# Two transformer blocks on one core: part of the opening's modulation weights moved from VectorE to TensorE, and filler products beside waits in the opening and in two norms

### Which function is being tuned?

```
sc = silu(c)
mod = sc @ w_ada[i] + b_ada[i]                    # 1024 x 6144 weights, float32
sh_m, sc_m, g_m, sh_f, sc_f, g_f = split(mod, 6)
h = rms_norm(x, norm_mix[i]) * (1 + sc_m) + sh_m
y = attention(h @ w_qkv) @ w_o    in layer 0;   short_conv(h) in layer 1
x = x + g_m * y
h = rms_norm(x, norm_ffn[i]) * (1 + sc_f) + sh_f
x = x + g_f * swiglu(h, w_gate_up[i], w_down[i])
```

### Which lines change?

SP's loads stay. DVE leaves half 6 out and starts chunk 3's accumulator with half 7. PE multiplies half 6 itself, between the transposes of x and the sums of chunk 2; `first_direct` takes the half chunk's number now. POOL's first load into half 6's buffer waits for a new semaphore that PE raises after this product. `keep_busy` is called 12 times ahead of half 3, 8 times ahead of chunk 3's sums, and 20 times instead of 10 behind them. In norm 1, 5 calls stand ahead of `mod_cols` and 10 behind the transposes; in the first norm of layer 1, 16 behind the transposes.

```diff
@@ gpsimd: ada
                 if layer == c0 == 0:
-                    used.n = 5
+                    used.n = 4
+                    pool.wait_ge(ada_direct, 1)
                     chunk(4)
@@ vector: first_ada
-                    if k == 0 and h in (0, 2, 4, 6):
+                    if k == 0 and h in (0, 2, 4, 7):
                         i = dve.tensor_scalar(acc, w, s, None, ALU.mult)
...
             rms_apply()
-            for h in (4, 5, 6, 7):
+            for h in (4, 5, 7):
                 first_ada(h)
@@ tensor
-            def first_direct(c):
-
-                h = 2 * c + 1
+            def first_direct(h):
+
+                c, half = divmod(h, 2)
                 pe.wait_ge(ada_first[h % 6], 32 if h >= 6 else 16)
...
-                        i = pe.matmul(o, first_halves[h][:, k, q * P:(q + 1) * P], scol[:, UK + k:UK + k + 1], **flags)
+                        i = pe.matmul(o, first_halves[h][:, k, q * P:(q + 1) * P], scol[:, UK * half + k:UK * half + k + 1], **flags)
...
             first_sums(0)
-            first_direct(1)
+            keep_busy(12, 0)
+            first_direct(3)
             pe.wait_ge(ada_used, usedd.up())
             first_sums(1)
             pe.wait_ge(xn_ready, xn.up())
             transposes(tv)
+            first_direct(6).then_inc(ada_direct, 1)
             pe.wait_ge(ada_used, usedd.up(2))
             first_sums(2)
-            pe.wait_ge(ada_used, usedd.up(2))
+            keep_busy(8, 0)
+            pe.wait_ge(ada_used, usedd.up())
             first_sums(3).then_inc(mod_sums, 1)
             msum.up()
-            keep_busy(10, 0)
+            keep_busy(20, 0)
             pe.wait_ge(mod_taken, mtk.up())
@@ tensor: norm 1
             pe.wait_ge(ada_used, usedd.up(8))
+            keep_busy(5, 0)
             mod_cols(0, 1, 3)
             turn_halves(0)
+            keep_busy(10, 0)
             pe.wait_ge(mod_taken, mtk.up())
@@ tensor: first norm of layer 1
             mod_cols(1, 0, 3)
             turn_halves(0)
+            keep_busy(16, 0)
             pe.wait_ge(mod_taken, mtk.up(2))
```

More of the change, by code:

```diff
@@ L203, in build @@
         ada_acc = sem("ada_acc")
+        ada_direct = sem("ada_direct")
         sc_ready = sem("sc_ready")
```

### What does the profiler show before the change?

One profiled execution on the slowest core, in us unless ns is written; L12 is line 12 of the kernel. 1 busy time (PEld: TensorE's weight loads), 2 busy tenths in 40 slices (PEclk: granted clock), 3 DMA queues, 4 the chain that ended last, 5 costly groups with the idle time before them and its releaser, 6 DMA issues.

```text
span 1377.8 us, 19404 instructions
## 1 busy us (share of the span) xinstructions
PE 1322.4 (96%) x7424; PEld 1134.9 (82%) x7424; DVE 1041.4 (76%) x1079; ACT 762.5 (55%) x782; POOL 79.0 (6%) x83
## 2 busy tenths in 40 slices
PE   5999999999999899999999999999999989999996
PEld 5988878888899788887999888888889968888884
DVE  7887878888877674554576668899886457889997
ACT  2665533333534534443472557777757565777773
POOL 0000000000100000000000010000011200000000
PEclk9999999999999999999999999999999999999998
DMA  9997589997675575557433346999995511799991
GB/s 357 388 325 237 180 280 306 308 308 267 243 244 187 179 264 185 181 189 247 159 123 114 102 139 225 322 347 343 353 364 183 186 62 62 263 313 345 355 341 61
DMA packets 209485, 331.91 MB, mean 241 GB/s; under 512 B 9520, under 2 KB 146416, under 8 KB 208896
## 3 DMA queue, kind: packets, MB, share of 16 engines
q1 hardware_dynamic: 195824, 278.81, 59.9%
q0 software_dynamic: 13584, 52.03, 11.1%
HBM read 327.66 MB, written 3.15 MB: 240 GB/s over the span
## 4 chain that ended last, share of the span: by engine, by line
PE 85%; DVE 8%; ACT 3%; DMA 3%; issue 1%; POOL 0%; SPq 0%; DVEq 0%; ACTq 0%
PE ps L2388 24%; PE ps L2390 23%; PE ps L2389 23%; DVE w_low L1479 2%; ACT w_high L729 2%; PE ps L2931 2%; PE ps L3169 1%; DMA small<-in_w_ada 1%; PE ps L2488 1%; DMA raw<-in_w_mem_kv 1%; PE ps L2767 1%; PE ps L3065 1%; DVE features L1631 1%; DVE h_low L2252 1%; PE ps L2499 1%
## 5 line engine op out<-in xcount | busy, mean ns | idle before, releaser
L1479 DVE TENSOR_TENSOR w_low<-raw,w_high 128x2048 fp32r<-128x2048 f32 (+1 forms) x254 | 594.0, 2343 | 216.4 <-ACT w_high L729 214.0
L729 ACT ACTIVATE w_high<-raw 128x2048 fp32r<-128x2048 f32 (+1 forms) x254 | 484.3, 1908 | 289.8 <-PE ps L2390 265.9
L2388 PE MATMUL ps<-w_high,h_high 128*128 128x512 f32 (+1 forms) x888 | 349.9, 394 | 8.2 <-DVE h_low L1611 4.0
L2390 PE MATMUL ps<-w_high,h_low 128*128 128x512 f32 (+1 forms) x888 | 343.0, 386 | 0.0
L2389 PE MATMUL ps<-w_low,h_high 128*128 128x512 f32 (+1 forms) x888 | 342.6, 386 | 0.0
L2388 PEld LDWEIGHTS ps<-w_high,h_high 128*128 128x128 f32 x888 | 166.9, 188 | 42.7 <-issue 6.4
L2390 PEld LDWEIGHTS ps<-w_high,h_low 128*128 128x128 f32 x888 | 166.8, 188 | 34.3
L2389 PEld LDWEIGHTS ps<-w_low,h_high 128*128 128x128 f32 x888 | 167.1, 188 | 31.3 <-issue 0.2
L2388 PE MATMUL ps<-h_high,w_high 128*128 128x256 f32 x592 | 172.0, 291 | 2.3 <-DVE h_low L1611 2.3
L2390 PE MATMUL ps<-h_high,w_low 128*128 128x256 f32 x592 | 168.3, 284 | 0.0
L2389 PE MATMUL ps<-h_low,w_high 128*128 128x256 f32 x592 | 168.2, 284 | 0.0
(11 more groups left out here) (394 smaller groups left out, 1399.6 us busy)
## 6 DMA issues: line engine op xcount, KB each, us to landing
raw<-in_w_down SPq DMA_DIRECT2D x124, 512.0 KB, 5.0
raw<-in_w_gate_up SPq DMA_DIRECT2D x88, 512.0 KB, 5.4
scratch<-in_w_ada POOLq DMA_DIRECT2D x40, 1024.0 KB, 5.6
raw<-in_w_gate SPq DMA_DIRECT2D x80, 512.0 KB, 5.0
raw<-in_w_up SPq DMA_DIRECT2D x80, 512.0 KB, 6.1
raw<-in_w_qkv SPq DMA_DIRECT2D x24, 512.0 KB, 16.7
raw<-in_w_o SPq DMA_DIRECT2D x24, 512.0 KB, 4.7
raw<-in_w_in SPq DMA_DIRECT2D x24, 512.0 KB, 5.0
```

The lines of the kernel that those rows point to most:

```text
L729: act.activation(wh[u % SPL][:, :, 0:w], raw[u % RAW][:, :, 0:w], ACT.Copy).then_inc(h_split, 1)
L1479: dve.tensor_tensor(wl[u % SPL][:, :, 0:w], raw[u % RAW][:, :, 0:w], wh[u % SPL][:, :, 0:w].bitcast(F32), ALU.subtract).then_inc(l_split, 1)
L2388: pe.matmul(o, h1, h2, start=start, stop=False, skip_group_check=True)
L2390: return pe.matmul(o, l1, h2, start=False, stop=stop, skip_group_check=True)
```

### How fast was the old version?

| | us |
|---|---|
| median of 3 runs (range) | 1379.62 (1377.52 to 1383.66) |
| the profiled execution | 1379.45 |
| its span | 1377.8 |
| PE busy | 1322.4 (96%) |
| DVE busy | 1041.4 (76%) |
| ACT busy | 762.5 (55%) |
| POOL busy | 79.0 (6%) |

### What did the forecast say?

PE bounds the kernel (busy 96% of the span, 85% of the chain), so a later first product counts one for one; opening +4.6, norm 1 +0.5, layer 1's norm -0.6 make +4.5 on 1379.45: 1384.0 us, range 1377 to 1391.

### What happened to the run time?

The edit hardly moved the run time (+0.47%).

| | median of 15 runs, us | range |
|---|---|---|
| before | 1381.88 | 1377.52 to 1383.66 |
| changed | 1388.50 | 1383.95 to 1391.98 |

The ratio is 1.0047, with a 95% interval of 1.0036 to 1.0058: 6.6 us slower. The median of before over 15 runs lies 2.3 us above the one of three runs that the forecast had (1379.62). The profiled execution of the changed kernel took 1383.95 us, the shortest of its 15; that of before took 1379.45, 2.4 us under its median.

What follows compares the result with a forecast made beforehand.

Steps and rivals of the forecast that it cites:

- chance of 0.6: Whole kernel: chance that the result counts as the same, within 0.5% (6.9 us); slower had 0.35, faster 0.05.
- rival B: Opening: TensorE's clock stays down after half 3, +9.2 us there, 1388.6 us with the norms; chance 0.2.
- the forecast's walk: Opening: fillers raise PE's clock, it falls twice, 40 last fillers decide; first product at 43.5 instead of 38.9 us, +4.6.
- DVE's half chunk: Opening: DVE's saved half 6 is worth nothing, hidden by the landing of w_qkv; uncovered it would gain 1 us.
- Rival A: Opening and norms: the clock stays up once raised, opening 0, not slower, 1378.6 us; chance 0.25.
- The PE transpose and the clock: Opening: the clock comes back after the low transposes ending at 27.3 us, against the skill's rule; half 6 then runs high, 3.5 us.
- POOL's chunk 4: Opening: its load waits for PE's product of half 6, 1 to 5 us later but still in time; costs nothing.
- Norm 1: Norm 1's fillers: +1.4 us if the clock falls, -0.3 if it doesn't; mean taken, +0.5.
- the first of my two cases: Norm 1: the clock falls at 158.4 us all the same, last 9 of 32 sums and six transposes low, +1.4 us.
- Layer 1's norm: First norm of layer 1: 32 filler records cost +1.1 us, the avoided clock fall behind 363 us gives -1.7; -0.6 together.

Runs made afterwards that it cites:

- e3: Changed kernel without any of its new fillers, so only half 6 moved to PE, ten filler calls at the opening's end: ratio 1.0029 to before.
- e1: Changed kernel without the fillers of the two norms, so the opening's changes only: ratio 1.0060 to before.
- e4: Kernel before with only the opening's fillers (12 and 8 calls, 20 for 10 at the end), DVE keeping half 6: ratio 1.0009.
- e5: Changed kernel with 10 instead of 20 filler calls behind the opening's last sums: ratio 1.0047 to before.
- e6: Changed kernel with two filler calls behind the first, second and third eight one-column records of each half PE multiplies: ratio 1.0067 to before.
- e10: Kernel before with only 10 filler calls behind the transposes of layer 1's norm: ratio 0.9989.
- e2: Kernel before with only the fillers of the two norms: ratio 1.0009.
- e7: Kernel before with 16 products of 1 x 1 (32 records) ahead of half 3, in time PE stands anyway: ratio 1.0020.

### Why was the prediction right, and where it was off?

- **Which way and how much.** Forecast +4.5 us and 1384.0; measured +6.6 and 1388.5, within 1377 to 1391. The chance of 0.6 stood on "within 0.5%", 6.9 us; the ratio of 1.0047 lies there, its interval reaches over the edge. The changed kernel's 6.6 us lie about halfway between the forecast's +4.5 and rival B's +9.1, so the median does not decide between the two sizes: the trace that follows the forecast's walk is of the fastest execution, and that it was this one which was profiled is luck. Of the 4.5 us by which 1384.0 is short, 2.4 are the base (1379.45, against 1381.88 over 15 runs) and 2.1 the change itself.
- **The walk through the opening.** Step by step, forecast and trace: fillers to 19.5 and 19.48; half 3 to 23.0 and 23.46; sums to 23.9 and 25.17; transposes to 27.3 and 28.61; half 6 to 30.8 and 32.43; sums 32.5 and 33.91; fillers 36.2 and 37.46; last sums 37.9 and 39.03; 40 fillers to 43.5 and 45.35. In this execution the mechanism is the one forecast, with both falls of the clock. Two terms were too small: the first fall comes within half 3 and not behind the sums of chunk 1, so half 3 takes 3.98 us, not 3.5, and the sums 1.71, not 0.9; and the last fillers take 6.3, not 5.5. The term as a whole is +6.4 in place of +4.6.
- **DVE's half chunk is worth nothing.** Right: half 7 is taken on landing at 28.75 (forecast 28.6), then DVE waits 2.95 us for ACT and 2.36 for PE; in e3 1.86 and 4.38.
- **Rival A, the clock stays up: not seen.** The changed kernel, e1, e4, e5 and e6 have the 24 fillers; in each of the five profiled executions the clock rose in them and was down again by 24 us. Its floor was also wrong: with the fillers in place the first product could not be at 38.9, since unit 0 lands 1.2 us later (e4, 40.16). I had written that its place in the queue doesn't change; its place didn't, but another queue's packet got in front of it.
- **Rival B, the clock stays down behind half 3: seen in e5 and e6.** It had a chance of 0.2 as a case of its own, and 1388.6 in total; the median of 1388.5 meets that number from a base that is 2.4 us higher. The prices of its walk held (half 6 low in 6.69 us), the end didn't: in e5 the clock was up from 40.8 us on, ahead of the last fillers, and its first product is 6.1 us late, not 9.2. The forecast counted on one outcome where the same code has at least two, and how many of the 15 executions took which is open.
- **The PE transpose and the clock.** The changed kernel's clock came back at 29.3, with 16 transposes and one-column records before it, and in e10 at the end of the transposes; in e5 and e6 it stayed down across them. The Trainium skill's rule ("TensorE: Matmul & The Clock Gate", "Part 4: PE-mode transpose") that transposes don't count as PE-busy goes ill with the first two, though one-column records stand in both stretches as well; the clearest case is norm 1 of before, where the low stretch holds hardly anything but transposes. The trace decides, but the return is not to be counted on.
- **POOL's chunk 4.** Issued at 32.88, 3.2 us later than the earlier trace rows; PE stood 0.2 us in all from 46 to 160 us, as in the earlier trace rows, and from the first product to norm 1's first record are 115.7 us, 115.9 before. No cost.
- **Norm 1.** +1.39 in the trace, the number of the first of my two cases (+1.4), not their mean of 0.5. The fall came with the transposes (32 sums in 3.49 us, all high, then 16 transposes in 3.31), not within the sums as that case had it. **Layer 1's norm.** +1.08 for the fillers, -1.7 for the fall that is gone: -0.6 as forecast. But e2's execution shows it the other way: the clock falls within mod_cols there and the 32 fillers run partly low, 367.90 - 355.86 = 12.0 us from first sum to product. And e5, with the same norms as the changed kernel, has no fall in norm 1 and one of 3.4 us in layer 1's. So neither term is settled by one execution.

### What carries over to other kernels?

Before work is moved to an engine that looks idle, price it at the clock at which that engine runs there, by the time per record; a product of one column costs as much per record here as a filler of 128 columns (0.109 and 0.108 us at 2.4 GHz), and in all five traces in which fillers had raised the clock ahead of half 3 it fell within the 40 such products that followed. Fillers delay nothing only inside a wait, and their length must fit at the lower clock as well; that they pay, no run here shows for certain. Work taken off an engine is worth nothing when a transfer ends last behind it: DVE gave up 3 us of work here and none of it showed. And where executions of one kernel come out in several ways, one trace is one of them: look where it lies among the runs before its sum is compared with the median.

### Not expected of the hardware

- **Instruction fetches take part in a saturated DMA stretch.** With a block of 16 KB, 1.1 us on one of the 16 engines, ahead of it, a transfer spread over all of them lands 1.2 us later. Its time moves with the number of instructions ahead of it: 36.4 us before, 28 us with 24 to 32 more records on PE (e4, e7). The Trainium skill, "Runtime: NRT & Kernel Launch", "Instruction fetch mechanics", says that an engine's instructions come in blocks of 16 KiB through a DMA queue of its own, mostly hidden. The traces agree as to PE: among its waits from 12 to 160 us in e7 none is for an instruction; the transfer beside it pays.
- **The clock's column can't be trusted ahead of the first change that it records.** It says 1.00 from 12 to 20 us in the changed kernel, while the fillers there run mostly at 0.230 a record.
- **Low stretches are not tied to a place in the code.** The same 32 records of norm 1 ran to their end at 2.4 GHz in the changed kernel (3.49 us), and in e7 the clock fell among them (4.36 us); the opening of before comes out in two ways (above). The runs of before spread over 6 us.
